# First norm applied behind the products, and a decay series on GpSimd, in a two-block transformer kernel

### What is the reference?

```python
def rglru_layer(x, norm_g, w_in, conv_w, conv_b, wr, br, wi, bi, lam, w_out):
    h = rmsnorm(x, norm_g)            # x * rsqrt(mean(x*x) + EPS) * g
    u = h @ w_in                      # 1024 -> 2 * 1536
    xb, gate = u[..., :LRU_WIDTH], u[..., LRU_WIDTH:]
    xb = causal_depthwise_conv(xb, conv_w, conv_b)
    xs = xb.reshape(bsz, seq, LRU_BLOCKS, LRU_BLOCK_W)
    r = jax.nn.sigmoid(einsum('bshi,hij->bshj', xs, wr) + br)
    i = jax.nn.sigmoid(einsum('bshi,hij->bshj', xs, wi) + bi)
    log_a = -LRU_C * r * jax.nn.softplus(-lam)
    a = jnp.exp(log_a)
    b = jnp.sqrt(-jnp.expm1(2.0 * log_a)) * (i * xb)
    _, hs = lax.associative_scan(_linear_combine, (a, b), axis=1)
    return x + (hs * jax.nn.silu(gate)) @ w_out
```

### Which lines change?

x is no longer scaled before it is turned: one set of turns feeds both the residual and the split, and the first product uses x times the gain alone. The inverse root is spread over the partitions by two small products (`first_roots`), and each output bank of `w_in` is multiplied by it on VectorE (`x_scale` for xb, `rooted` in `gate_out` for the gate, now for all six gate chunks); the convolution then reads the scaled copy. The order of loads at the start alternates halves of x and of the first weight chunk. On VectorE the splits of the weights stand ahead of a chunk's convolution instead of behind it. The series of the decay factor moves to GpSimd (`decay_scale`) with one reciprocal left on VectorE, and stands in GpSimd's program ahead of the first part of the second pair's gate weights and of `stack(0)`. The loads of small parameters (`rows_b`, constants, positions, sinks) move from GpSimd's queue to SyncE's, behind the fourth gate chunk. `pieces_again` issues the eight `GATE_AGAIN` loads of a pair, as before.

```diff
-        SQ, XNF = 24, 32
+        SQ = 24
         x_tok = tiles(48, 8).rearrange("p (b d) -> p b d", b=TB)
-        x_rst = tiles(XNF, 8).rearrange("p (b d) -> p b d", b=TB)
-        XB, GATE, RR, II, AA = 0, 12, 24, 36, 48
-
+        XB, GATE, RR, II, AA, XU = 0, 12, 24, 36, 48, 56
+
+
+        def x_unit(c):
+
+            return tiles(XU + 2 * (c % 2), 2)
...
-            for tb in range(TB):
-                sp.dma_start(x_tok[:, tb, :], xt[:, tb, :]).then_inc(x_in[tb], 16)
+            first = I["a_w_in"][0].rearrange("(k p) n -> p k n", p=P)[:, :, 0:T]
+            for j in range(2):
+                sp.dma_start(x_tok[:, :, 512 * j:512 * j + 512], xt[:, :, 512 * j:512 * j + 512]).then_inc(x_in[j], 16)
+                sp.dma_start(stage[:, 0, j, :].rearrange("p (b n) -> p b n", b=4), first[:, 4 * j:4 * j + 4, :])\
+                    .then_inc(stage_in[j], 16)
...
-            for pair, place in enumerate((gate_st, gate_hi)):
-                pool.wait_ge(set_done, 4 + pair)
-                for w, name in enumerate(("a_gate_r_w", "a_gate_i_w")):
+            def pieces(pair, first, last):
+
+                place = (gate_st, gate_hi)[pair]
+                for w, name in list(enumerate(("a_gate_r_w", "a_gate_i_w")))[first // 6:(last + 5) // 6]:
                     blocks = I[name][0].rearrange("(g b) i j -> b i g j", b=4)
-                    for b, r, n, p, c in GATE_PIECES:
...
-                if pair == 1:
-                    stack(0)
-                    stack(1)
...
+            def decay_scale():
+
+                steps = [0]
+
+                def step(op):
+                    steps[0] += 1
+                    op.then_inc(lam_step, 1)
+                    pool.wait_ge(lam_step, steps[0])
+
+                e, den, z, z2, ser, big = (lam[:, j, :] for j in range(1, 7))
+                pool.wait_ge(lam_e, 2)
+                pool.tensor_scalar(den, e, 2.0, 1.0, ALU.add, ALU.mult).then_inc(lam_den, 1)
+                step(pool.tensor_scalar(big, par_a[:, LAM:LAM + LT], LRU_C / 2, 0.0, ALU.mult, ALU.min))
+                pool.wait_ge(lam_inv, 1)
+                step(pool.tensor_tensor(z, z, e, ALU.mult))
+                step(pool.tensor_tensor(z2, z, z, ALU.mult))
+                step(pool.tensor_scalar(ser, z2, 1.0 / 15.0, 1.0 / 13.0, ALU.mult, ALU.add))
+                for n in (11, 9, 7, 5, 3):
+                    step(pool.tensor_tensor(ser, ser, z2, ALU.mult))
+                    step(pool.tensor_scalar(ser, ser, 1.0 / n, 1.0, ALU.add, ALU.mult))
+                step(pool.tensor_tensor(ser, ser, z2, ALU.mult))
+                step(pool.tensor_scalar(ser, ser, 1.0, -LRU_C, ALU.add, ALU.mult))
+                step(pool.tensor_tensor(ser, ser, z, ALU.mult))
+                pool.tensor_tensor(lam[:, 7, :], ser, big, ALU.add).then_inc(lam_ready, 1)
+
+            pool.wait_ge(set_done, 5)
+            pieces(0, 0, 12)
+            pieces_again(0)
+            decay_scale()
+            pieces(1, 0, 4)
+            stack(0)
+            stack(1)
+            pieces(1, 4, 12)
+            pieces_again(1)
...
-            def turn_ahead(k):
-
-                if k >= 2:
-                    pe.wait_ge(xs_a, k // 2)
-                pe.wait_ge(xs_d, k // 2 + 2)
-                if k >= 3:
-                    pe.wait_ge(xl_ready, k - 2)
-                if k == 2:
-                    pe.wait_ge(par_ready, 1)
+            def first_turns(first):
+
+                for k in range(first, first + 4):
+                    if k >= 4:
+                        pe.wait_ge(xl_ready, k - 3)
+                    for tb in range(TB):
+                        c = k // 4 * T + tb * P
+                        mm = pe.transpose(bank[k % 4][:, c:c + P], x_tok[:, tb, k * P:(k + 1) * P], ident)
+                    mm.then_inc(xt_done, 1)
+
+            def first_chunk():
+
+
+
+                for k in range(KD):
+                    h, kk = divmod(k, 4)
+                    if k == 0:
+                        pe.wait_ge(w_first_hi, 1)
+                        pe.wait_ge(xl_ready, 1)
+                        for m in range(2):
+                            for a in (a_hi, a_lo):
+                                pe.matmul(bank[4][:, m * T:(m + 1) * T], w_hi[:, 0, m * P:(m + 1) * P], a[:, 0, :],
+                                          start=m == 0 and a is a_hi, stop=False, skip_group_check=True)
+                        pe.wait_ge(w_first, 1)
+                        for m in range(2):
+                            pe.matmul(bank[4][:, m * T:(m + 1) * T], w_lo[:, 0, m * P:(m + 1) * P], a_hi[:, 0, :],
+                                      start=False, stop=False, skip_group_check=True)
+                        continue
+                    if kk == 0:
+                        pe.wait_ge(w_first, h + 1)
+                    if kk == 2:
+                        pe.wait_ge(w_done, h + 1)
+                    pe.wait_ge(xl_ready, k + 1)
+                    for m in range(2):
+                        mm = passes(bank[4][:, m * T:(m + 1) * T], h, kk * T + m * P, k, False, k == KD - 1)
+                    if kk == 3:
+                        mm.then_inc(ring_free, 1)
+                    if k == 1:
+                        pe.wait_ge(x_in[1], 16)
+                        first_turns(4)
+
+            def first_roots():
+
+                pe.wait_ge(rstd_ready, 1)
                 for tb in range(TB):
-                    mm = pe.transpose(bank[5 + k % 3][:, tb * P:(tb + 1) * P], x_rst[:, tb, k * P:(k + 1) * P], ident)
-                mm.then_inc(xt_done, 1)
+                    mm = pe.matmul(bank[6][:, tb * P:(tb + 1) * P], n_rstd[:, tb:tb + 1].to_broadcast([P, P]),
+                                   ident, start=True, stop=True)
+                mm.then_inc(first_rb, 1)
...
+                    if chunk == C_X + 1 and k == 3:
+                        first_roots()
...
-            for tb in range(TB):
-                pe.wait_ge(x_in[tb], 16)
-                for m in range(KD):
-                    c = (m % 2) * T + tb * P
-                    mm = pe.transpose(bank[m // 2][:, c:c + P], x_tok[:, tb, m * P:(m + 1) * P], ident)
-                    if tb == 1 and m % 2:
-                        mm.then_inc(acc_done, 1)
+            pe.wait_ge(x_in[0], 16)
+            first_turns(0)
             warm(WARM[1])
-            turn_ahead(0)
-            turn_ahead(1)
...
-                if c == 1:
+                if c >= 2:
+                    pe.wait_ge(x_scaled, c - 1)
+                if c:
+                    col_chunk(C_X + c, 4 + c % 2)
+                else:
+                    first_chunk()
                     pe.wait_ge(par_ready, 1)
...
+            def first_hi(k):
+
+                act.wait_ge(xt_done, k + 1)
+                f(a_hi[:, k, :], bank[k % 4][:, k // 4 * T:k // 4 * T + T], ACT.Identity, scale=GAINS[0][:, k:k + 1])\
+                    .then_inc(xh_ready, 1)
+
+            def first_weights(h, part):
+
+                if part == 0:
+                    act.wait_ge(stage_in[h], 16)
+                at = slice(part * 2 * T, (part + 1) * 2 * T)
+                f(w_hi[:, h, at], stage[:, 0, h, at], ACT.Copy).then_inc((w_first_hi, hi_done)[part], 1)
+
+            def square_part(tb):
+
+                f(tiles(SQ + 4 + 2 * tb, 2), x_tok[:, tb, 512:D], ACT.Square, accum_out=fin_ms[:, 2 + tb:3 + tb])\
+                    .then_inc(ms_part_a, 1)
...
+            act.wait_ge(par_ready, 1)
+            first_hi(0)
+            first_hi(1)
+            first_weights(0, 0)
+            first_hi(2)
+            first_weights(0, 1)
+            first_hi(3)
+            for k in range(4, KD):
+                act.wait_ge(xl_ready, k - 3)
+                first_hi(k)
+            first_weights(1, 0)
+            first_weights(1, 1)
+            square_part(0)
+            hi(2)
+            square_part(1)
+            hi(3)
...
-            def normalised_hi(k):
-                act.wait_ge(xt_done, k + 1)
-                f(a_hi[:, k, :], bank[5 + k % 3][:, 0:T], ACT.Identity, scale=GAINS[0][:, k:k + 1]).then_inc(xh_ready, 1)
...
+                    act.wait_ge(x_scaled, c + 1)
                     for m in range(2):
                         t = 2 * c + m
-                        f(tiles(XB + t), bank[4 + c % 2][:, m * T:(m + 1) * T], ACT.Identity,
+                        f(tiles(XB + t), x_unit(c)[:, m * T:(m + 1) * T], ACT.Identity,
...
+            dve.wait_ge(x_in[0], 16)
+            for tb in range(TB):
+                dve.tensor_tensor_reduce(tiles(SQ + 2 * tb, 2), x_tok[:, tb, 0:512], x_tok[:, tb, 0:512], 1.0, 0.0, ALU.mult, ALU.add,
+                                         accum_out=fin_ms[:, tb:tb + 1]).then_inc(ms_part_d, 1)
...
-            def rooted_x(tb, j):
-
-                dve.tensor_scalar(x_rst[:, tb, j * T:(j + 1) * T], x_tok[:, tb, j * T:(j + 1) * T], n_rstd[:, tb:tb + 1], 1.0,
-                                  ALU.mult, ALU.mult).then_inc(xs_d, 1)
...
+            first_lo(0)
```

(180 more changed lines are left out.)

22 lines of the change are left out of this document (removed).

### Where does the old version spend its time?

How to read it: one execution, slowest core, us unless ns; L and a number is a source line. 1 busy time by engine, 2 the same in 40 slices (tenths; PEclk the granted TensorE clock), 3 DMA queues, 4 the chain that set the end, 5 groups by cost and what they waited for, 6 DMA issues and landing times.

```text
span 784.9 us, 14573 instructions
## 1 busy us (share of the span) xinstructions
PE 776.7 (99%) x5321; PEld 711.4 (91%) x5321; DVE 585.6 (75%) x892; ACT 488.0 (62%) x761; POOL 106.9 (14%) x195
## 2 busy tenths in 40 slices
PE   9999999999999999999999999999999999999997
PEld 8999999998998888888888899999999888888885
DVE  5989997978868887776459664796588887787443
ACT  7799946788675655554346565764756665555334
POOL 9697100157100000000000031000000000000000
PEclk9999999999999999999999999999999999999999
DMA  8663565633646766666665544445555676665651
GB/s 264 188 181 118 171 212 161 211 112 110 188 126 181 226 191 187 187 195 202 190 189 163 185 147 151 127 144 161 182 165 157 195 213 189 195 184 184 195 178 54
DMA packets 101557, 136.57 MB, mean 174 GB/s; under 512 B 5320, under 2 KB 86912, under 8 KB 101504
## 3 DMA queue, kind: packets, MB, share of 16 engines
q1 hardware_dynamic: 99232, 133.23, 55.4%
q0 software_dynamic: 2112, 2.54, 1.3%
q10 hardware_dynamic: 160, 0.07, 0.1%
HBM read 134.78 MB, written 1.05 MB: 173 GB/s over the span
## 4 chain that ended last, share of the span: by engine, by line
PE 91%; DVE 4%; ACT 3%; issue 1%; DMA 0%; ACTq 0%
PE bank L595 30%; PE bank L658 20%; PE bank L660 11%; PE bank L603 8%; PE bank L704 8%; PE bank L751 5%; PE bank L752 3%; DVE w_lo L1729 2%; DVE arena L1942 1%; PE bank L945 1%; PE bank L927 1%; ACT arena L1216 1%; PE bank L952 1%; ACT w_hi L1216 1%; ACT acts L1216 1%
## 5 line engine op out<-in xcount | busy, mean ns | idle before, releaser
L1729 DVE TENSOR_TENSOR w_lo<-stage,w_hi 128x1024 fp32r<-128x1024 f32 x249 | 305.3, 1231 | 124.5 <-ACT w_hi L1216 123.9
L1216 ACT ACTIVATE w_hi<-stage 128x1024 fp32r<-128x1024 f32 (+1 forms) x251 | 262.5, 1052 | 117.5 <-PE bank L595 41.7
L595 PE MATMUL bank<-acts,w_hi 128*128 128x256 f32 x1520 | 277.6, 285 | 0.9 <-DVE w_lo L1729 0.4
L658 PE MATMUL bank<-acts,w_hi 128*128 128x512 f32 x704 | 244.8, 392 | 0.0
L595 PEld LDWEIGHTS bank<-acts,w_hi 128*128 128x128 f32 x1520 | 236.5, 192 | 3.6 <-issue 1.7
L595 PE MATMUL bank<-acts,w_lo 128*128 128x256 f32 x760 | 214.9, 283 | 0.0
L660 PE MATMUL bank<-acts,w_lo 128*128 128x256 f32 x704 | 197.2, 280 | 0.0
L658 PEld LDWEIGHTS bank<-acts,w_hi 128*128 128x128 f32 x704 | 131.7, 187 | 29.2
L595 PEld LDWEIGHTS bank<-acts,w_lo 128*128 128x128 f32 x760 | 145.6, 192 | 0.0
L660 PEld LDWEIGHTS bank<-acts,w_lo 128*128 128x128 f32 x704 | 133.1, 189 | 0.0
L1216 ACT ACTIVATE arena<-bank 128x512 f32<-128x512 f32 (+1 forms) x79 | 43.6, 561 | 63.6 <-PE bank L660 45.9
(11 more groups left out here) (221 smaller groups left out, 810.2 us busy)
## 6 DMA issues: line engine op xcount, KB each, us to landing
stage<-ffn_w_gate SPq DMA_DIRECT2D x44, 512.0 KB, 4.2
stage<-ffn_w_up SPq DMA_DIRECT2D x44, 512.0 KB, 4.4
stage<-ffn_w_down SPq DMA_DIRECT2D x44, 512.0 KB, 3.8
stage<-w_in SPq DMA_DIRECT2D x40, 512.0 KB, 3.6
stage<-a_w_in SPq DMA_DIRECT2D x24, 512.0 KB, 4.6
stage<-b_w_in SPq DMA_DIRECT2D x16, 512.0 KB, 3.7
stage<-a_w_out SPq DMA_DIRECT2D x12, 512.0 KB, 3.7
stage<-b_w_out SPq DMA_DIRECT2D x8, 512.0 KB, 3.5
```

The lines of the kernel that those rows point to most:

```text
L595: mm = pe.matmul(dst, w[:, slot, c:c + P], a[:, k, :] if isinstance(k, int) else a[:, bass.ds(k, 1), :], start=start and n == 0, stop=stop ...
L658: pe.matmul(two[p][:, m, :], w_hi[:, half % RING, c:c + P], wide(acts[:, k, :, :]), start=k == 0, stop=False, skip_group_check=True)
L1216: return nc.scalar.activation(out_, in_, func, **kw)
L1729: dve.tensor_tensor(w_lo[:, n % RING, 0:w], src, w_hi[:, n % RING, 0:w].bitcast(F32), ALU.subtract)\
```

### How long did it take before?

| | |
|---|---|
| median of three runs | 786.79 us |
| the profiled execution | 786.78 us, its span 784.9 us |
| TensorE matmul busy | 776.7 us (99%) |
| VectorE busy | 585.6 us (75%) |
| ScalarE busy | 488.0 us (62%) |
| GpSimd busy | 106.9 us (14%) |
| chain that ended last | TensorE 91%, VectorE 4%, ScalarE 3% |
| granted TensorE clock | 1.000 |

### Did it help?

Slower: a run takes 2.1% more time than it did.

The changed kernel takes 803.45 us, the median of four runs (803.31 to 803.95), against 786.79 us before: 16.7 us slower, ratio 1.0213 with a 95% interval of 1.0198 to 1.0228. The profiled span is 801.5 us. The work has hardly changed (first lines of the page of the kernel after: engine, busy us, share of the span, instructions); TensorE is busy 2.1 us longer, and the rest of the 16.7 us it stands idle.

A forecast was written before the change was run, and what follows sets the result against it. TensorE was taken to bound the kernel; the early start was held to be swallowed by the wait, so 786.8 + 9.1 - 0.9 = 795.0 us, with a range of 789.0 to 798.5 us.

The forecast's parts named there:

- TensorE would wait at the first gate group: Last products of the first gate group: TensorE resumes 9.1 us later than before, waiting for GpSimd's stacking copies.
- The early start: Start of the kernel: sixteen turns fewer and no root ahead, first chunk ending near 15.7 us, 1.9 us gained.
- The terms of the stack's end: GpSimd before the first gate group: reciprocal, series steps, load issues and stacking copies in turn, done at 46.5 us.
- The reciprocal: VectorE, needed by the decay series: behind the second convolution, put at 33 us against 31.67 us before.
- the seventeen steps: Decay series on GpSimd: dependent steps behind the reciprocal, about 0.35 us each, 6.0 us.
- the four issues: GpSimd, before stacking: four load issues at 594 ns, 2.4 us.
- the copies: GpSimd: eight stacking copies needed by the last products of the first gate group, 5.1 us.
- Giving back 0.9 us later: Later small idle gaps of TensorE: weights split ahead during the wait may give back about 0.9 us.
- The step that failed: VectorE: bank scalings and splits push back the second convolution and so the reciprocal, put at 33 us.
- The strongest way to the other side: Series much earlier or overlapping, stacking ends before TensorE arrives, 1.9 us stay gained: 784.9 us; chance of faster 0.13.

### Why was the prediction wrong?

The main cause of the slowdown is the multiplication of the six xb banks on VectorE, with the handoffs that it brings. With the series put back on VectorE, and VectorE's and ScalarE's order as before, the kernel took 800.84 us with these six multiplications and 787.06 us without them: 13.8 us, for six operations of 0.69 us each. In the changed kernel's own order, with the splits of the weights ahead of a chunk's convolution, it took 801.32 us with them and 793.61 us without: 7.7 us, and there the order by itself makes up the other 6.5 us. The second cause is the decay series in front of GpSimd's stacking copies, 8.1 us when it was put into the kernel before together with the moved loads alone (794.98 us). The two overlap. All of the change but the series costs 14.5 us (801.32 us with the series back on VectorE), the whole 16.7. By the traces, TensorE of the changed kernel waits 10.0 us for the stack and 2.2 us for splits of weights, and VectorE gets ahead meanwhile (it is busy 4.4 of the 10 us from 50 us on); with the series back TensorE waits 1.2 and 9.4 us. What the multiplications alone cost with the series left in front of the stack was not run.

The time forecast was 795.0 us, in a range of 789.0 to 798.5; measured were 803.45 us. Point by point:

- That it would be slower, and that TensorE would wait at the first gate group for copies behind the series: borne out. The wait was 10.03 us, and TensorE went on 12.6 us later than before, where 9.1 were forecast. This mechanism was right and was mis-sized by 3.5 us.
- The early start, forecast at 1.9 us: mis-sized, 0.33 us. The first products did begin 1.3 us earlier, but the first eight took 1.85 us, where eight take 1.0 at 0.12 us each, and later ones waited 0.88 us for the split of the second half of the first weights. VectorE made that split behind its last four splits of x, for which it had itself stood idle 1.71 us, since TensorE makes the second half of the turns only at 10.97 us, behind its first products.
- The terms of the stack's end, forecast at 46.5 us: it was 49.98. The reciprocal came at 34.67 us (33 forecast), the seventeen steps took 7.8 us (6.0), the four issues 2.5 (2.4), the copies 4.7 (5.1).
- Giving back 0.9 us later: wrong in sign. From the first gate group on another 4.0 us were lost (from +12.6 to +16.6), of which 2.1 are the half clock behind the long wait and 2.0 a wait for a split of weights that VectorE delivered late.
- The step that failed is the price of the norm's part on VectorE. The bank scalings and the splits were let act on one item, the reciprocal, and every other wait of TensorE for VectorE was put at nothing, without a reason. VectorE had no time to spare in this stretch, whatever its 75% over the span says: in the kernel before it was busy 9.89 of the 10 us from 30 us on.

```profile
30.00:40.00 10.00, 10.00 (x86) 10.00 (x85) 9.89 (x25) 5.48 (x9) 7.68 (x14) 1.00 0.30 88
```

With the order of before and the series on VectorE, each scaling lengthened VectorE's turn per chunk by 2.1 us (35.7 against 27.4 us from the first to the fifth convolution), and TensorE's waits for splits of weights rose from 1.3 to 10.2 us: VectorE and ScalarE, and not TensorE, set the pace there. In the changed kernel the long wait at the stack hid this, and for the experiments it misled me again: with the series back on VectorE I expected 790 to 793 us and measured 801.32.

That the forecast of 795.0 us is the time of the kernel with the series alone (794.98 us) is in part luck. In that kernel TensorE went on 7.1 us later, where the forecast had 9.1, and half clock, which the forecast did not have, followed.

The strongest way to the other side, that the series runs early enough, did not come: its steps began at 35.05 us, behind the second convolution, later still than forecast.

What stays open: the price of the new order by itself. Without the scaling it costs 6.5 us (793.61 against 787.06 us), but part of that are 3.6 us of waits for banks, where the changed kernel has 1.6. And the 4.0 us lost behind the first gate group were read from the trace, not tried by an experiment of their own.

### What carries over to other kernels?

An operation added to an engine is priced by the loop it enters: count what that engine does per chunk in that stretch, with the handoffs to and from its neighbours, against the time of the engine that sets the pace; a busy share over the span says nothing of it. The longest wait on a page is not what removing its cause is worth: here 10.0 us of wait were worth 2.1 us, because a second limit stood right behind it; put each part of a change alone into the old kernel before blaming the part that shows. And a long chain of small dependent steps belongs behind whatever another engine waits for in the same program, not ahead of it.

### What did the runs show of the hardware?

Steps of the series were stretched by VectorE. Undisturbed, they follow each other every 0.29 us (35.05, 35.34, 35.63), so that seventeen would take 4.9 us; they took 7.8. The four longest, of 0.58 to 0.93 us, end 0.06 to 0.07 us behind an operation of VectorE that reads two tensors from SBUF: GpSimd's step from 36.29 us ends at 37.22, and VectorE's split below ends at 37.15. The Trainium skill, page "SBUF — State Buffer", section "SBUF: two separate sides", says that a VectorE operation with two SBUF inputs and a GpSimd operation that reads SBUF exclude each other for a whole instruction; the trace agrees, with 0.93 us for a step that takes 0.2 alone.

```profile
36.19 0.96 DVE L1795 TENSOR_TENSOR w_lo<-gate_st,w_hi 128x768 fp32r<-128x768 f32 x1
```

The other way round too: while GpSimd makes its copies, the convolution from the scaled SBUF copy takes 2.88 and 2.78 us (from 38.04 and 46.14 us, with the scaling, the old order and the series on VectorE), else 2.45 or 2.46; from the bank, without the scaling, it took 2.42 or 2.43 us, beside GpSimd's copies too. Moving an operand from PSUM to SBUF thus brought VectorE into GpSimd's way.

The clock fell behind much shorter waits than 10 us. With the old order, the scaling and the series on VectorE, TensorE waited 2.57 us up to 25.36 us, and the windows below follow, at 0.50 (1.2 GHz) and then back towards 1.00 (2.4 GHz). Without the scaling in the new order a wait of 1.96 us had the same effect, while in the changed kernel the wait of 2.02 us that ended at 80.35 us had none (1.00 in each microsecond behind it). A product followed the one before every 0.21 us at 0.50 and every 0.12 us at 1.00. The Trainium skill, page "TensorE: Matmul & The Clock Gate", section "Part 1: The HAM clock gate", says that the throttled state is the default and activity releases it; the trace agrees in that the clock fell behind a wait and rose while products ran, from 0.50 to 0.86 in the window from 29 us on. That the low level is the default, no run here shows.

```profile
26.00:27.00 1.00, 1.00 (x6) 1.00 (x6) 0.95 (x2) 0.99 (x3) 0.00 (x0) 0.50 0.44 104
27.00:28.00 1.00, 1.00 (x6) 1.00 (x6) 0.43 (x1) 0.54 (x1) 0.00 (x0) 0.50 1.02 355
...
29.00:30.00 1.00, 1.00 (x9) 1.00 (x9) 0.40 (x1) 0.48 (x1) 0.00 (x0) 0.86 1.00 270
```
